# Three stage borders of a two-block transformer forward, with the last output tile and the next stage's first three input tiles computed by halves of the 512 tokens

## What was changed

In `HALVES` the tokens are cut in two times 256. `SPLIT` is 3.

TensorE: output tile 7 is computed first for all input tiles on the first half of the tokens (in its old bank), then on the second half into another bank (`ps_s[1]`), reading the same weight tiles again. The norm of the first half (sums, spread) stands between the products of the second half, that of the second half between the products of the next stage's lead. The lead's input tiles 0 to 2 are computed first on the first half of the tokens, then on the second; tiles 3 to 7 as before. The fillers and `lead_first` are gone. The slots of output tile 7 are given back by the second half.

ScalarE and VectorE: squares, roots, scaling, additions and the halves of the split follow by halves of the tokens for tiles 0 to 2. For tiles 3 to 7 the scaling is two instructions of 256 columns, since the halves' spread lies in two banks; the rest is whole. The copy of output tile 7 to `y_all` is two copies, and the second one counts `st.free`. Scaling and adding all go through `ps_s[0]`. Output tile 6 is now released by a semaphore of its own (`y6_made`) instead of by its weight slot.

```diff
@@ TensorE: the lead of the next stage @@
+            def half_lead(st, k, half, border, first):
+                cols = HALVES[half]
+                made, ready, at = (x_hi_made, h_ready, first) if half else (xa_made, ha_ready, SPLIT * border)
+                if k % 2 == 0:
+                    pe.wait_ge(split_made, st.first_slot + k // 2 + 1)
+                pe.wait_ge(made, at + k + 1)
+                s, t = (st.first_slot + k // 2) % RING, BANKS * (k % 2)
                 for c in range(BANKS):
...
+                    if k == 0 and half == 0:
+                        bank_free(st, c)
+                    ps = banks[st.banks[c]][:, cols]
+                    nc.tensor.matmul(ps, w_hi[:, s, t + c, :], h_hi[:, k, cols], start=(k == 0 and half == 0), stop=False)
+                    nc.tensor.matmul(ps, w_lo[:, s, t + c, :], h_hi[:, k, cols], start=False, stop=False)
+                pe.wait_ge(ready, at + k + 1)
                 for c in range(BANKS):
...
+                    mm = nc.tensor.matmul(banks[st.banks[c]][:, cols], w_hi[:, s, t + c, :], h_lo[:, k, cols], start=False, stop=False)
+                if half and k % 2:
+                    mm.then_inc(slot_done, 1)
+            def border_lead(st, border):
+                first = n["h"]
+                half_lead(st, 0, 0, border, first)
+                border_sums()
+                half_lead(st, 1, 0, border, first)
+                border_rstd()
+                half_lead(st, 2, 0, border, first)
+                for k in range(SPLIT):
+                    half_lead(st, k, 1, border, first)
+                for k in range(SPLIT, st.kt):
+                    pe.wait_ge(h_ready, first + k + 1)
+                    lead_step(st, k, h_hi, h_lo)
...
@@ TensorE: the last output tile @@
-            def turning(st, count):
-                    nc.tensor.matmul(banks[st.banks[0]][:, 0:P], const("ones"), const("ident"), start=True, stop=True)
-                turning(then, 4)
...
-                turning(then, 2)
...
-                turning(then, 9)
...
+            def half_tiles(st, first, end, half, x_hi, x_lo):
+                cols = HALVES[half]
+                bank = ps_s[1] if half else banks[st.banks[DT - 1]]
+                for k in range(first, end):
+                    tile = (DT - 1) * st.kt + k
+                    if k == 0 and half == 0:
+                        bank_free(st, DT - 1)
+                    if k == 0 or tile % SLOT_TILES == 0:
+                        pe.wait_ge(split_made, st.first_slot + tile // SLOT_TILES + 1)
+                    at, t = (st.first_slot + tile // SLOT_TILES) % RING, tile % SLOT_TILES
+                    nc.tensor.matmul(bank[:, cols], w_hi[:, at, t, :], x_hi[:, k, cols], start=(k == 0), stop=False)
+                    nc.tensor.matmul(bank[:, cols], w_hi[:, at, t, :], x_lo[:, k, cols], start=False, stop=False)
+                    mm = nc.tensor.matmul(bank[:, cols], w_lo[:, at, t, :], x_hi[:, k, cols], start=False, stop=(k == st.kt - 1))
+                    if half and t == SLOT_TILES - 1:
+                        mm.then_inc(slot_done, 1)
+                return mm
+            def last_block(st, x_hi, x_lo, sq):
+                tiles = st.kt
+                half_tiles(st, 0, tiles - 3, 0, x_hi, x_lo)
                 n["rms"] += 1
                 n["y"] += 1
+                border.update(st=st, sq=sq[:, (DT - 1) % 2, :])
                 take_t(rms_ready, n["rms"])
                 pe.wait_ge(y_sq_used, (DT - 2) * n["y"])
...
+                half_zero(0)
+                half_sums(rstd_in, 0, False)
+                half_tiles(st, tiles - 3, tiles, 0, x_hi, x_lo).then_inc(ya_made, 1)
+                pe.wait_ge(s_used, n["unit"])
+                out_free()
+                half_tiles(st, 0, 3, 1, x_hi, x_lo)
+                pe.wait_ge(ya_sq, n["y"])
+                half_sums(border["sq"], 0, True).then_inc(ya_sum, 1)
+                half_tiles(st, 3, 6, 1, x_hi, x_lo)
+                pe.wait_ge(ra_used, n["y"])
+                half_rstd(0, ps_o).then_inc(ya_rstd, 1)
+                half_tiles(st, 6, tiles, 1, x_hi, x_lo)
+            def border_sums():
+                half_zero(1)
+                half_sums(rstd_in, 1, False)
                 pe.wait_ge(y_sq, DT * n["y"])
...
+                half_sums(border["sq"], 1, True).then_inc(y_sum, 1)
+            def border_rstd():
+                pe.wait_ge(border["st"].free, DT)
                 pe.wait_ge(rms_used, n["rms"])
...
+                half_rstd(1, ps_s[1]).then_inc(y_rstd, 1)
...
@@ ScalarE: the first half's square and root, then the next input @@
+                nc.scalar.activation(small["root_warm"][:], small["eps_d"][:], ACT.Sqrt)
+                act.wait_ge(ya_made, n["y"])
+                nc.scalar.activation(sq[:, (DT - 1) % 2, HALVES[0]], banks[st.banks[DT - 1]][:, HALVES[0]], ACT.Square).then_inc(ya_sq, 1)
+                act.wait_ge(ya_sum, n["y"])
+                if n["rms"]:
+                    act.wait_ge(rms_used, n["rms"])
+                nc.scalar.activation(rms[:, 0:2], ps_t[:, 0:2], ACT.Sqrt, scale=1.0 / D, bias=small["eps_d"][:]).then_inc(ra_ready, 1)
...
+                def first_half(i):
+                    act.wait_ge(xa_ready, SPLIT * (n["y"] - 1) + i + 1)
+                    nc.scalar.activation(h_hi[:, i, HALVES[0]], x_res[:, i, HALVES[0]], ACT.Copy, scale=gain(i)).then_inc(xa_made, 1)
                 n["next"] += 1
+                first_half(0)
+                first_half(1)
+                act.wait_ge(slot_done, st.made(DT - 1))
+                nc.scalar.activation(sq[:, (DT - 1) % 2, HALVES[1]], ps_s[1][:, HALVES[1]], ACT.Square).then_inc(y_sq, 1)
+                first_half(2)
+                act.wait_ge(y_sum, n["y"])
+                nc.scalar.activation(rms[:, 2:4], ps_t[:, 2:4], ACT.Sqrt, scale=1.0 / D, bias=small["eps_d"][:]).then_inc(rms_ready, 1)
+                n["rms"] += 1
                 for i in range(DT):
                     act.wait_ge(x_ready, first + i + 1)
...
+                    if i < SPLIT:
+                        nc.scalar.activation(h_hi[:, i, HALVES[1]], x_res[:, i, HALVES[1]], ACT.Copy, scale=gain(i)).then_inc(x_hi_made, 1)
                     else:
...
+                        x_half(i, gain)
+                    x_square(i, x_squares[:, i, :] if i else ps_t[:])
...
@@ VectorE @@
+                def scaled_y(i, half):
+                    cols = HALVES[half]
+                    step.wait()
+                    step(nc.vector.scalar_tensor_tensor(ps_s[0][:, cols], y_all[:, i, cols], gain(i), spread[half][:, cols], ALU.mult, ALU.mult),
+                         o_taken if i == DT - 1 and half else None)
+                def add(i, half):
+                    step.wait()
+                    cols = HALVES[half] if i < SPLIT else slice(0, T)
+                    step(nc.vector.tensor_tensor(x_res[:, i, cols], ps_s[0][:, cols], x_res[:, i, cols], ALU.add), x_ready if half else xa_ready)
...
+                dve.wait_ge(ra_ready, n["y"])
+                inverse(0, ra_used)
+                dve.wait_ge(ya_rstd, n["y"])
+                scaled_y(0, 0)
+                for i in range(SPLIT):
+                    add(i, 0)
+                    if i + 1 < SPLIT:
+                        scaled_y(i + 1, 0)
+                        rest(i, 0)
+                dve.wait_ge(y_sq, DT * n["y"])
+                step.wait()
+                step(nc.vector.tensor_copy(y_all[:, DT - 1, HALVES[1]], ps_s[1][:, HALVES[1]]), st.free)
+                rest(SPLIT - 1, 0)
                 dve.wait_ge(rms_ready, n["rms"])
...
+                inverse(1, rms_used)
                 dve.wait_ge(y_rstd, n["y"])
...
+                scaled_y(0, 1)
+                for i in range(DT):
+                    add(i, 1)
+                    if i + 1 < DT:
+                        if i + 1 >= SPLIT:
+                            scaled_y(i + 1, 0)
+                        scaled_y(i + 1, 1)
+                    rest(i, 1)
...
```

More of the change, by code:

```diff
@@ L655, in lead @@
+            def lead(st, x_hi, x_lo, ready, then=None):
+                for k in range(st.kt):
+                    ready(k)
+                    lead_step(st, k, x_hi, x_lo)
                     if then is not None:
@@ L888, in _, with half_sums @@
             n["h"] += DT
-            def square_sums(src, last):
-                for b in range(BLOCKS):
+            def half_sums(src, half, last):
+                for b in (2 * half, 2 * half + 1):
                     mm = nc.tensor.matmul(ps_t[:, b:b + 1], src[:, b * P:(b + 1) * P], const("ones")[:, 0:1],
-                                          start=False, stop=last and b == BLOCKS - 1)
+                                          start=False, stop=last and b % 2 == 1)
                 return mm
-            def turning(st, count):
-                bank_free(st, 0)
-                for _ in range(count):
```

(39 more changed lines are left out.)

127 lines of the change are left out of this document (62 added, 65 removed).

## What the kernel has to compute

```python
for layer in range(DEPTH_2):
    u = rmsnorm(h, norm_g[layer, 0])
    mem_kv = mem_n @ w_mem_kv[layer]
    if kind == 0:
        y = mixer_window_attn(u, mem_kv, ...)
    elif kind == 1:
        y = mixer_hgrn2(u, mem_kv, ...)
    ...
    h = h + rmsnorm(y, norm_g[layer, 1])
    f = conv_ffn(rmsnorm(h, norm_g[layer, 2]), ffn_w_in[layer], ...)
    h = h + rmsnorm(f, norm_g[layer, 3])
```

## Baseline

| | us |
|---|---|
| runs | 2369.21, 2367.55, 2377.3 |
| median | 2369.21 |
| profiled execution, its own time | 2367.43 |
| its span, first to last instruction | 2365.6 |
| TensorE busy in the span | 2338.2 (99%) |
| GpSimd busy | 1620.0 (68%) |
| VectorE busy | 1177.5 (50%) |
| ScalarE busy | 648.0 (27%) |

### One profiled run, no edit

How to read it: one execution, slowest core, us unless ns; L and a number is a source line. 1 busy time by engine, 2 the same in 40 slices (tenths; PEclk the granted TensorE clock), 3 DMA queues, 4 the chain that set the end, 5 groups by cost and what they waited for, 6 DMA issues and landing times.

```text
span 2365.6 us, 31358 instructions
## 1 busy us (share of the span) xinstructions
PE 2338.2 (99%) x11222; PEld 1908.7 (81%) x11222; DVE 1177.5 (50%) x1987; ACT 648.0 (27%) x1248; POOL 1620.0 (68%) x2225
## 2 busy tenths in 40 slices
PE   8999999999999999999999999999999999999998
PEld 6877778888888888777788888887888888888886
DVE  4336654333311324577358553045888875756402
ACT  3223321002201212455221110025667652111011
POOL 8664558777877877657569887763455447988872
PEclk9999999999999999999999999999999999999999
DMA  4233223232333332222222333322222212333332
GB/s 172 89 100 96 81 81 98 95 94 96 98 98 98 94 122 97 80 72 90 73 88 94 96 97 98 98 82 70 72 65 71 71 63 83 96 98 98 98 97 63
DMA packets 63406, 214.40 MB, mean 91 GB/s; under 512 B 6688, under 2 KB 10912, under 8 KB 63136
## 3 DMA queue, kind: packets, MB, share of 16 engines
q1 hardware_dynamic: 60528, 206.55, 27.2%
q10 hardware_dynamic: 2736, 5.96, 0.8%
HBM read 210.38 MB, written 2.10 MB: 90 GB/s over the span
## 4 chain that ended last, share of the span: by engine, by line
PE 49%; DVE 3%; ACT 1%; issue 0%; POOL 0%; DVEq 0%
PE acc L591 12%; PE acc L593 12%; PE acc L592 12%; PE acc L944 1%; PE acc L943 1%; PE acc L945 1%; PE ps_o L776 1%; PE ps_s L1147 1%; PE ps_s L734 1%; PE ps_s L591 1%; PE ps_s L593 1%; PE ps_s L592 1%; PE ps_s L1136 0%; PE ps_o L1206 0%; PE ps_s L944 0%; PE ps_s L943 0%
## 5 line engine op out<-in xcount | busy, mean ns | idle before, releaser
L556 POOL TENSOR_TENSOR w_lo<-w_raw,w_hi 128x256 fp32r<-128x256 f32 (+1 forms) x1532 | 1201.2, 816 | 188.7 <-ACT w_hi L1621 174.9
L550 POOL CAST w_hi<-w_raw 128x512 fp32r<-128x512 f32 x688 | 434.7, 661 | 518.3 <-DMA w_raw<-stream 478.7
L591 PE MATMUL acc<-h_hi,w_hi 128*128 128x512 f32 x1701 | 676.8, 398 | 1.0 <-DVE h_lo L1739 1.0
L593 PE MATMUL acc<-h_hi,w_lo 128*128 128x512 f32 x1701 | 663.4, 390 | 0.0
L592 PE MATMUL acc<-h_lo,w_hi 128*128 128x512 f32 x1701 | 662.4, 389 | 0.0
L591 PEld LDWEIGHTS acc<-h_hi,w_hi 128*128 128x128 f32 x1701 | 320.0, 188 | 68.6 <-issue 2.9
L593 PEld LDWEIGHTS acc<-h_hi,w_lo 128*128 128x128 f32 x1701 | 319.3, 188 | 67.6
L592 PEld LDWEIGHTS acc<-h_lo,w_hi 128*128 128x128 f32 x1701 | 319.8, 188 | 65.2 <-issue 2.2
L1320 ACT ACTIVATE probs<-probs,neg_max 128x256 f32<-128x256 f32 (+5 forms) x160 | 86.9, 547 | 128.3 <-DVE neg_max L1852 128.2
L1817 DVE TENSOR_TENSOR hid_tmp<-acc,rstd_in 128x512 f32<-128x512 f32 x82 | 56.7, 692 | 129.7 <-PE acc L593 127.5
L591 PE MATMUL acc<-u_hi,w_hi 128*128 128x512 f32 x256 | 99.6, 389 | 0.0
(11 more groups left out here) (430 smaller groups left out, 3939.4 us busy)
## 6 DMA issues: line engine op xcount, KB each, us to landing
w_raw<-stream SPq DMA_DIRECT2D x384, 512.0 KB, 3.5
toeplitz<-ext_in ACTq DMA_DIRECT2D x16, 256.0 KB, 2.8
out<-x_res SPq DMA_DIRECT2D x8, 256.0 KB, 2.3
x_res<-x_in SPq DMA_DIRECT2D x3, 512.0 KB, 6.7
mem<-mem_in ACTq DMA_DIRECT2D x1, 1024.0 KB, 6.7
consts<-consts_in SPq DMA_DIRECT2D x1, 656.0 KB, 9.4
x_res<-x_in SPq DMA_DIRECT2D x2, 256.0 KB, 4.9
rope<-rope_in ACTq DMA_DIRECT2D x1, 512.0 KB, 7.6
```

What stands on the lines that cost most here:

```text
L550: nc.gpsimd.tensor_copy(hi[:, half], raw[:, half]).then_inc(hi_made, 1)
L556: nc.gpsimd.tensor_tensor(lo[:, part], raw[:, part], f32(hi[:, part]), ALU.subtract).then_inc(low_quarter if not end else split_made if i ...
L591: nc.tensor.matmul(ps, hi, x_hi[:, k, 0:cols], start=(k == 0), stop=False)
L593: mm = nc.tensor.matmul(ps, lo, x_hi[:, k, 0:cols], start=False, stop=(k == st.kt - 1))
```

## Timing with the edit

About level: a run takes 0.35% more time than it did.

The changed kernel takes 2377.53 us (median of 17 runs, 2375.31 to 2380.72), the kernel before 2368.42 in the same measurement: a ratio of 1.0035, interval 1.0027 to 1.0042. That is 9.1 us slower, under the 0.5% that counted as no change, inside the range and 5.5 us above the forecast.

The account below looks back on a forecast made before the run. TensorE's products cover 99% of the span; a border costs 7.86 us beyond them. Two borders at +1.3 us and one at +0.2 make +2.9 in all on 2369.21: 2372 us, range 2362 to 2383.

Parts of the forecast that it names:

- rival 2: The clock falls in the borders' new waits, 2.2 us a fall: 2379 to 2385 us with one or two a border; chance 0.21.
- The first half's norm costs TensorE nothing but its matmuls: Border after a_out: the norm's other steps lie beside the second half's products of the last output tile, which run to 5.37.
- Half products 0.119 apart: Products on 256 columns take 0.119 us each, two of them 0.0113 more than a full product; 2.8 us in all.
- TensorE waits 1.9 us at its fourth bank, 0.4 after ffn_out0: Lead tile 0, first half: the fourth bank waits for VectorE's copy of the last output tile's second half.
- A wait of 0.3: Start of the lead's second half: TensorE waits 0.3 us until ScalarE's high half is there at 13.5.
- A second wait, 2.1 us: Lead tile 3: TensorE waits 2.1 us for its low half, which VectorE finishes at 20.5 us.
- t = 0: Zero of the border's step count: the end of the last output tile's first half of the tokens.
- the lead is even: Behind lead tile 3: VectorE needs 2.76 us a tile, TensorE's products 2.72, so at most a few tenths of waiting.
- Rival 1: The two waits are not there, as VectorE reaches the copy and tile 3 in time: 2360 us; chance 0.17.
- costed at nothing: The last tile's weight slots come free later; priced at zero, at most 4.6 us if GpSimd's cover were gone.

Follow-up runs that it names:

- the copy's count: Changed kernel with the eighth count of `st.free` given by the first half's copy and a semaphore of its own for the second half's: 2371.39 us, ratio 1.0014.
- the first four experiments: Against the changed kernel: copy's count moved, 2371.39 us; nine fillers ahead of tile 3, 2378.99; tiles 3 to 7 scaled in one operation, 2378.92; GpSimd held longer, 2394.47.

## Afterwards

### Why the prediction was right or wrong

The size of the change fell where the prediction put it, within 0.5% and inside the range, but the sum was 5.7 us short of the profiled execution (+2.9 against +8.6). The median, 2377.53, lies above the 2367 to 2377 that the prediction gave to its own mechanism; it is inside only because the whole range took in the lower part of rival 2. That much is luck.

- *The first half's norm costs TensorE nothing but its matmuls*: right, no wait there. *Half products 0.119 apart*: right; in the timeline they are 0.12 apart.
- *TensorE waits 1.9 us at its fourth bank, 0.4 after ffn_out0*: right, 1.84, 0.22 and 1.84, and for the reason given, as the copy's count shows.
- *A wait of 0.3* at the second half: 0.24. *A second wait, 2.1 us*: 2.32, with the scalings ahead of it shown as its cause. From t = 0 to tile 3 the forecast was 20.5 us; 1194.43 to 1215.33 is 20.9. These 0.4 in borders 1 and 3 and 0.3 in border 2 are the small part of the miss, 1.1 in all.
- *"From there VectorE needs 2.76 us for a tile [...] So the lead is even, with at most a few tenths to wait"*: this step failed. The term was the low half, taken at 0.85 to 1.0, near the 0.93 of the earlier trace rows; it measured 1.09 to 1.24 beside GpSimd (border 2) and 0.75 with GpSimd held. Of the 0.32 by which VectorE's 3.08 a tile exceeds 2.76, 0.23 is the low half (1.23 with its start instead of 1.0); nearly all the rest is the scalings' starts. Border 2 pays 1.2 for it. The prediction saw GpSimd's share in that border only, at 0.2 a tile, and left it out of the sum.
- *Rival 2, the clock falls in the new waits*: given 0.21 and priced 2.2 a fall. It came on top of the forecast and not in its place: the profiled execution has two falls, and tile 3 of border 1 took 4.45 us (1215.33 to 1219.78) instead of 2.72. That is 1.7 a fall, in each of two borders, in place of VectorE's 1.2. Together 1.1 + 1.2 + 2 x 1.7 is 5.7, the miss.
- *Rival 1* was false, and *costed at nothing* held: no new wait for weights.

At full clock 1.1 and three times 1.2 make 4.7 over the forecast, +7.6 in all; with the fillers in both waits +7.3 was measured. So the forecast would have been short without the clock too.

What stays open is why a wait of 2.3 us brings the clock down in one border and not in the next. Over the first four experiments made and the changed kernel (one profiled execution each), 11 of 20 waits of 1.8 to 2.3 us were followed by a fall. The length is not the whole condition: behind 0.84 us the clock fell in two of four cases, behind waits of 1.14 to 1.17 in none of five.

### What to carry to other kernels

When a norm is hidden by halves, the wait moves to the engine that does the element-wise work: list that engine's instructions ahead of the one that is waited for, and move out of its way each count that somebody else needs (a copy that frees a bank) before adding work. Take the pace of such an engine from rows in which its neighbours run as they will run, not from its best row. Where fillers are taken out, every new wait of 1 to 2 us between products has to be priced with the clock, per execution and not for certain. An engine that is held back has to catch up later: look at what its work without pauses does to its neighbours there.

### What the runs showed of the hardware

- The granted clock fell to the 1.2 GHz level after waits of only 1.76 to 2.33 us between dense products, and in two executions after 0.84; once down it stayed for 3 to 7 us with TensorE busy for most or all of them, at 1.7 or 3.4 us of loss. A wait of the same length in the next border left it alone.
- A fall that comes where another engine sets the pace costs less than its length says: the profiled span is 2374.2 us with 3.4 lost at the low level, and 2373.5 with fillers in both waits and nothing lost.
- A low half of 128x512 with both inputs in SBUF takes 0.75 us with GpSimd idle and, in lead tiles 3 to 6 of border 2, 1.09 to 1.24 while GpSimd splits weights (0.75 to 1.02 in the borders of the kernel before); an add with one input in PSUM takes 0.69 in both.
- A VectorE operation of 128x512 with one tensor input and its output in SBUF (L2211), 0.55 to 1.13 us in the changed kernel, took 17.21 us in two places of one execution while GpSimd split weights without a break, and ended 0.29 us after GpSimd's last instruction.
